# A two-layer decoder trunk on one core: a shared SBUF area at a multiple of 64 bytes, late tiles turned in other banks, step-size rows, weight pairs and x tiles moved

## The chip, the cores and the metric

One NeuronCore of a Trainium2 chip runs the whole program in one launch. The metric is the device time of one execution in microseconds (us); of several runs the median is taken.

## The reference

x is (1, 1024, 1024) in float32. Two layers, each a mixer and a feed-forward network (FFN), then a last norm; every part is normed ahead of itself and added to x.

```python
for layer in range(2):
    h = rmsnorm(x, mix_norm_w[layer])
    x = x + (attn_pool_mixer if layer == 0 else ssd_mixer)(h, ...)
    h = rmsnorm(x, ffn_norm_w[layer])
    x = x + (silu(h @ w_gate) * (h @ w_up)) @ w_down      # hidden 2816
return rmsnorm(x, final_norm_w)
# ssd_mixer: z, x/B/C and dt = h @ w_in; depthwise causal conv of 4 taps and SiLU on x/B/C;
# dt = softplus(dt + bias); a chunked state scan (chunks of 128, 4 groups of 8 heads);
# y * silu(z), RMSNorm by group, @ w_out
```

## The kernel before, in words

**Arithmetic.** Large products run on TensorE in three passes on operands that are split into a high part (`_hi`, copied by ScalarE) and a rest (`_lo`, by GpSimd or VectorE): hi times hi, hi times lo, lo times hi. The FFN's gate and up products and the SSD layer's x/B/C projections use a Strassen-like scheme of seven block products M1 to M7 (`product`, `q_product`), each 3 passes of 4 matmuls of 512 columns (`product_pass`, L2156). M1, M2, M3 and M5 move the normed tokens `xn_hi`, `xn_lo` (M5 of the projections `t1_hi`, `t1_lo`); M6 and M7 move sums of token blocks, `comb_hi` and `comb_lo`, and M4 moves `t4_hi`, `t4_lo`. The order of one pair of column blocks is M1g, M4u of the pair before, M2g, M5g, M6g, M3g, M7g, M1u, M4g, M2u, M5u, M6u, M3u, M7u (g gate or first block, u up or second block); there are 11 pairs in an FFN layer and 5 1/2 in the projections (`NQ` = 6, without a u in the last).

**Where it lies.** SBUF has, in this order, `xres` (the residual x), `xn_hi`, `xn_lo`, 14 units of 4 KB for weights (`unit_at`), small constants (`gconst` with 4,704 bytes in a partition, `small` with 704, `eps`, `neg_sink`), and then the shared area of 48 KB (L168 to L171). `at(name, start, ...)` places a tile in the shared area: comb, t4, the SSD layer's `y_hi`, `y_lo`, `mdec`, `xdt`, `state` and others. The tiles ahead of it end at a multiple of 32 bytes.

**Down projection of the FFN.** 77 slices (7 products of 11), 12 matmuls each; a ring of five places (L293; slice 1 has a sixth) holds the slice's operands, places 0 to 2 in the weight units, places 3 and 4 in the shared area. SyncE's queue issues a slice's loads when TensorE has done the slice five earlier. In layer 0 that queue also loads the first B and C weight blocks (`bc_raw`, at slices 30 and 31) and the first projection pair (slice 55); ScalarE and GpSimd split the former at slices 40 and 44 (`BC_SLICES`). At slices 8 to 19 x tiles come back from DRAM (`parked_x`).

**The projections' start (`q_stage`).** Tokens are normed tile by tile and turned by TensorE: tiles 0 to 3 during the last slices, tiles 4 to 7 by `turn_T(0)` to `turn_T(3)` (L1945) between the B and C sums (`bc_sums`). All four use banks 0 and 1 or 4 and 5 by turns (`nt_banks`), so the third waits until VectorE has read the first. ScalarE's `turn_first` copies a turned tile three times, VectorE's `turn_sums` and `turn_rests` form the sums T1 to T3 and the rests, GpSimd's `turn_lo1` and `turn_t4` the rest of T1 and T4. The second half of the B and C sums needs all four tiles. Each pair's weights are two DMAs of 512-byte rows (`load_q`).

**The end of the projections.** The 32 columns of the step sizes (`dt_rows`, `folds`) run on TensorE between M6g, M3g and M7g of the last pair, into banks 4 and 5; VectorE's `step_sizes` then works out dt, the decays and, between them, the convolution taps (`taps`) of the last two rows, for which TensorE waits ahead of `token_major(0)` and of the z products.

**The scan (`ssd_group`, four groups of eight chunks).** SyncE's queue loads weight pieces, the decay rows `mdec` of each chunk when an earlier chunk's products are done, and in group 0, after piece 5, all eight x tiles (`x_back`), which VectorE needs when it adds the first outputs. The outputs have `y_hi`, `y_lo` as the stationary and `w_hi`, `w_lo` as the moving operand (`rows`-like `out_part`, through `mm3` at L1878 to L1880).

Of the kernel before, what the change touches and what calls it, by code (L numbers as in the profile page):

```python
# [93 lines left out]
def trunk(nc, x, mix_norm_w, ap_w_in, ap_sinks, pool_w, pool_scale, ap_w_out, ssd_w_in, ssd_conv_w,  # L94
# [40 lines left out]
    with ExitStack() as ctx:  # L135
# [31 lines left out]

        shared_at = nc.sbuf_base  # L168
        assert shared_at % 32 == 0
# [162 lines left out]

        def tail_banks(layer, i):
            return turn_banks(layer, TILE_ORDER.index(4 + i))
# [112 lines left out]
        NQ = 6  # L447
        Q_FIRST = FIRST_PAIR
# [12 lines left out]
        assert sorted(ROWS) == [(g, k) for g in range(G) for k in range(NCB)]  # L461

# [10 lines left out]
        def q_bank(m, n):  # L473
# [11 lines left out]
                      for s, n in ((0, "M1u"), (0, "M4g"), (0, "M2u"), (0, "M5u"), (0, "M6u"), (0, "M3u"), (0, "M7u"),  # L485
# [10 lines left out]
        q_val_order = Order([(n, i) for i in range(4) for n in ("T1", "T2", "T3")])  # L496
        q_turn_hi_order = Order([(n, i) for i in range(4) for n in ("B11", "B21")]
                                + [(n, i) for i in range(4) for n in ("V12", "B12", "B22", "T1", "T2")]
                                + [(n, i) for n in ("T3", "T4") for i in range(4)])
        q_turn_lo_order = Order([(n, i) for i in range(4) for n in ("B12", "B22")]  # L500
                                + [("T2", i) for i in range(4)] + [("T3", i) for i in range(1, 4)]
                                + [("T4", i) for i in range(4)])
        q_pool_order = Order([("T1", i) for i in range(4)] + [("T4", i) for i in range(4)] + [("T3", 0)])

        BC_SLICES = (40, 44)
# [93 lines left out]
        x_parked, x_back = [sem("x_parked0"), sem("x_parked1")], sem("x_back")  # L599
# [25 lines left out]
        def _(sp):  # L625
# [53 lines left out]
            def ffn(layer):  # L679
# [60 lines left out]
                for s in range(5, SLICES):  # L740
# [68 lines left out]
            q_stage()  # L809

            def ssd_group(g):
# [43 lines left out]
                for k in range(3, GP):  # L855
# [28 lines left out]
        def _(pool):  # L884
# [138 lines left out]
            def q_stage():  # L1023
# [9 lines left out]
                def q_sum(p, m, n):  # L1033
                    v = wv[m]
                    a11, a12, a21, a22 = v[:, 0:H2, 0:P], v[:, H2:, 0:P], v[:, 0:H2, P:], v[:, H2:, P:]
                    if n == 5:
                        pool.wait_ge(q_loaded[m], 32 * (p + 1))
# [36 lines left out]

                def sums_and_lo(p, m):
# [32 lines left out]
                for p in range(1, NQ):  # L1108
# [5 lines left out]
                    if last:  # L1114
                        pool.wait_ge(wdt_hi_done, 1)
                        pool.memset(f(ones[:, :]), 1.0).then_inc(wdt_split, 1)
                        pool.tensor_tensor(wdt_lo, wdt[:, :, :], f(wdt_hi), ALU.subtract).then_inc(wdt_split, 1)
                        pool.tensor_tensor(fold[0:2 * SH, :], ident[0:2 * SH, 0:SH], ident[0:2 * SH, SH:2 * SH], ALU.add)\
                            .then_inc(wdt_split, 1)
                    else:  # L1120
# [66 lines left out]
        def _(act):  # L1187
# [413 lines left out]
            def q_stage():  # L1601

                def q_hi_of(p, mn):
# [7 lines left out]
                    if n in (1, 2, 4):  # L1611
                        act.wait_ge(q_loaded[m], 32 * (p + 1))
# [16 lines left out]
                def turn_first(i):  # L1629
                    lo_k, hi_k = (nt_banks(4 + i)[:, r, :].rearrange("p (k c) -> p k c", c=P) for r in range(2))  # L1630
# [1776 lines left out]
```

## Time and profile before

| | us |
|---|---|
| median of three runs | 2345.95 |
| lowest and highest | 2344.97, 2352.09 |
| the profiled execution | 2347.72 |
| its span, first to last instruction | 2346.0 |

The page gives busy times of the engines over the span; PE is TensorE, PEld its weight loads, DVE VectorE, ACT ScalarE, POOL GpSimd, SP SyncE. A matmul's own duration is longer than its distance to the next, since they overlap; the distance is read from the starts of successive rows. Times in a timeline are us from the start of the span.

### The profile page before, as it was taken

Reading aid. Unit: us, or ns where it says so; the run is one execution under the profiler, and the core shown is the slowest. Engines: PE = TensorE matmul, PEld = TensorE weight load, DVE = VectorE, ACT = ScalarE, POOL = GpSimd, SP = SyncE. Lnnn points to the kernel's source line nnn. Section 1 sums busy time; section 2 is a strip of 40 time slices with the busy share of each in tenths; the row PEclk is TensorE's granted clock in tenths of the full one; section 3 lists DMA queues with packets and bytes.
Section 4 is the critical chain, followed back from the end, with each engine's and each line's share of the span. In section 5 each row is a group of like instructions: output and inputs, shape, how many; then the busy total and the mean of one; then the engine's idle time right before and its main releaser. Section 6 shows DMA issues by size and latency. Waiting matters only on the chain.

```text
span 2346.0 us, 28965 instructions
## 1 busy us (share of the span) xinstructions
PE 2296.3 (98%) x10698; PEld 1852.1 (79%) x10698; DVE 1313.0 (56%) x1716; ACT 1102.6 (47%) x2017; POOL 1322.6 (56%) x950
## 2 busy tenths in 40 slices
PE   8999999999999999899988999999999999999998
PEld 6876878888888778778867787888878888888887
DVE  7356753232327798645457484848763333335887
ACT  4056543333334446555457373737543333333445
POOL 3234287777764564677723242424388777774654
PEclk9999999999999999999999999999999999999999
DMA  5100323322227754133345232323222323227844
GB/s 159 54 23 16 116 86 107 113 94 109 98 94 285 254 162 158 36 115 110 92 147 179 86 113 81 117 81 108 99 78 93 117 86 117 86 99 267 259 147 157
DMA packets 179127, 281.45 MB, mean 120 GB/s; under 512 B 19360, under 2 KB 112428, under 8 KB 176428
## 3 DMA queue, kind: packets, MB, share of 16 engines
q1 hardware_dynamic: 175404, 267.68, 34.6%
q10 hardware_dynamic: 3584, 11.93, 1.3%
q8 instruction: 86, 1.41, 0.2%
q14 instruction: 53, 0.43, 0.1%
HBM read 209.71 MB, written 69.86 MB: 119 GB/s over the span
## 4 chain that ended last, share of the span: by engine, by line
PE 86%; DVE 4%; POOL 3%; DMA 3%; ACT 2%; issue 2%; SPq 0%; ACTq 0%; POOLq 0%; DVEq 0%
PE ps L2159 41%; PE ps L1878 8%; PE ps L1880 7%; PE ps L1879 7%; PE ps L2249 5%; PE ps L2253 5%; PE ps L2245 5%; PE ps L2536 1%; POOL p_lo L936 1%; POOL p_val L962 1%; PE ps L2528 1%; PE ps L2521 1%; POOL sq L1165 1%; PE ps L2082 1%; PE ps L2115 1%
## 5 line engine op out<-in xcount | busy, mean ns | idle before, releaser
L1015 POOL TENSOR_TENSOR s_lo<-s_val,s_hi 128x512 fp32r<-128x512 f32 x154 | 234.4, 1527 | 202.1 <-ACT s_hi L1528 201.2
L2806 DVE TENSOR_TENSOR xres<-ps,xres 128x512 f32<-128x512 f32 x132 | 90.5, 688 | 431.1 <-PE ps L2159 431.1
L911 POOL TENSOR_TENSOR w_lo<-w_raw,w_hi 128x1024 fp32r<-128x1024 f32 x50 | 119.3, 2387 | 282.1 <-ACT w_hi L1199 235.5
L936 POOL TENSOR_TENSOR p_lo<-p_val,p_hi 128x512 fp32r<-128x512 f32 x176 | 238.3, 1364 | 45.1 <-ACT p_hi L1340 34.0
L1340 ACT ACTIVATE p_hi<-p_val 128x512 fp32r<-128x512 f32 x176 | 110.9, 631 | 310.2 <-POOL p_val L962 310.2
L2159 PE MATMUL ps<-xn_hi,p_hi 128*128 128x512 f32 x704 | 191.1, 393 | 5.4 <-ACT xres L1443 5.4
L2159 PE MATMUL ps<-xn_lo,p_hi 128*128 128x512 f32 x704 | 190.7, 392 | 0.0
L2159 PE MATMUL ps<-xn_hi,p_lo 128*128 128x512 f32 x704 | 188.2, 389 | 0.0
L1528 ACT ACTIVATE s_hi<-s_val 128x512 fp32r<-128x512 f32 x154 | 96.8, 629 | 151.1 <-DMA d_val<-in_w_down 86.8
L1878 PE MATMUL ps<-xn_hi,w_hi 128*128 128x512 f32 x400 | 160.8, 402 | 4.2 <-DVE xres L3017 4.2
L2159 PEld LDWEIGHTS ps<-xn_hi,p_hi 128*128 128x128 f32 x704 | 131.5, 188 | 36.9 <-ACT p_hi L1340 6.2
L1880 PE MATMUL ps<-xn_hi,w_lo 128*128 128x512 f32 x400 | 156.6, 392 | 0.0
L1879 PE MATMUL ps<-xn_lo,w_hi 128*128 128x512 f32 x400 | 156.6, 391 | 0.0
L2159 PEld LDWEIGHTS ps<-xn_lo,p_hi 128*128 128x128 f32 x704 | 132.2, 188 | 29.1
L2159 PEld LDWEIGHTS ps<-xn_hi,p_lo 128*128 128x128 f32 x704 | 132.2, 188 | 28.8
L2249 PE MATMUL ps<-d_lo,s_hi 128*128 128x512 f32 x560 | 152.2, 392 | 0.8 <-DVE d_lo L2858 0.7
L2245 PE MATMUL ps<-d_hi,s_hi 128*128 128x512 f32 x560 | 152.2, 392 | 0.0
L2253 PE MATMUL ps<-d_hi,s_lo 128*128 128x512 f32 x560 | 151.3, 390 | 0.0
L2858 DVE TENSOR_TENSOR d_lo<-rows_v,d_hi 128x512 fp32r<-128x512 f32 x108 | 128.6, 1192 | 23.2 <-ACT d_hi L1531 22.5
L1199 ACT ACTIVATE w_hi<-w_raw 128x1024 fp32r<-128x1024 f32 x48 | 50.1, 1051 | 176.3 <-PE ps L1880 157.1
L1443 ACT ACTIVATE xres<-ps 128x512 f32<-128x512 f32 x132 | 77.9, 592 | 113.2 <-PE ps L2159 113.2
L936 POOL TENSOR_TENSOR p_lo<-wv_g,p_hi 128x512 fp32r<-128x512 f32 x66 | 95.6, 1449 | 57.1 <-ACT p_hi L1340 57.1
(358 smaller groups left out, 5607.3 us busy)
## 6 DMA issues: line engine op xcount, KB each, us to landing
s_val<-hidden SPq DMA_DIRECT2D x154, 256.0 KB, 2.9
hidden<-xres SPq DMA_DIRECT2D x20, 1792.0 KB, 6.6
wv_g<-in_w_gate SPq DMA_DIRECT2D x22, 1024.0 KB, 5.4
wv_u<-in_w_up SPq DMA_DIRECT2D x20, 1024.0 KB, 5.3
d_val<-in_w_down SPq DMA_DIRECT2D x70, 256.0 KB, 4.1
rows_v<-in_w_down SPq DMA_DIRECT2D x64, 256.0 KB, 3.8
mdec<-decay_sums SPq DMA_DIRECT2D x32, 512.0 KB, 4.2
xres<-parked_x SPq DMA_DIRECT2D x24, 512.0 KB, 7.1
```

Of the source, the lines that this page charges most:

```text
L911: pool.tensor_tensor(w_lo[piece.slot][:, :], raw[piece.raw][:, :], f(w_hi[piece.slot][:, :]), ALU.subtract).then_inc(lo_done, 1)
L936: pool.tensor_tensor(p_lo[n][:, :, :], src, f(p_hi[n][:, :, :]), ALU.subtract).then_inc(p_lo_done, 1)
L1015: pool.tensor_tensor(s_lo[i][:, :], s_val[i][:, :], f(s_hi[i][:, :]), ALU.subtract)\
L1340: act.activation(p_hi[n][:, :, :], src, ACT.Copy).then_inc(p_hi_done, 1)
L1878: pe.matmul(dst, l_hi, r_hi, start=first, stop=False, skip_group_check=reopened)
L1879: pe.matmul(dst, l_hi, r_lo, start=False, stop=False, skip_group_check=reopened)
L1880: return pe.matmul(dst, l_lo, r_hi, start=False, stop=last, skip_group_check=reopened)
L2159: ins = pe.matmul(bank, l_[:, k, :], r_[:, k, :], start=first and k == 0, stop=last and k == H2 - 1, skip_group_check=reopened)
L2245: pe.matmul(banks[t_], s_hi[i][:, t_ * P:(t_ + 1) * P], d_hi[i][:, :], start=p == 0, stop=False)
L2249: pe.matmul(banks[t_], s_hi[i][:, t_ * P:(t_ + 1) * P], d_lo[i][:, :], start=False, stop=False)
L2253: pe.matmul(banks[t_], s_lo[i][:, t_ * P:(t_ + 1) * P], d_hi[i][:, :], start=False, stop=False)\
L2858: dve.tensor_tensor(d_lo[i][:, :], down_operand(DOWN[j], p, i), f(d_hi[i][:, :]), ALU.subtract).then_inc(d_lo_done, 1)
```

## The change

The shared area is moved up to a multiple of 64 bytes by a pad of 32. `turn_at` gives the four late tiles banks 0 and 1, 4 and 5, 3 and 7, and 0 and 1 again, and the orders of ScalarE, VectorE and GpSimd go by it (`TURNS` = 0, 2, 1, 3); GpSimd starts its first sums only when three tiles are turned; the B and C sums end in another order. The B and C loads, their splits and the first pair's load come earlier among the down slices. A projection pair whose blocks lie side by side is loaded by one DMA. The step-size rows run ahead of M6g, into banks 6 and 7, with their weights split earlier, and `step_sizes` has the rows' sums and taps at other places. In group 0 the x tiles come back one or two at a time, each with its own semaphore.

```diff
+        if nc.sbuf_base % 64:
+            sb("shared_pad", [P, 8])
         shared_at = nc.sbuf_base
-        assert shared_at % 32 == 0
+        assert shared_at % 64 == 0
...
+        def turn_at(i):
+            return ps[:, 3:8:4, :] if i == 2 else nt_banks(4 + i % 3)
...
-        BC_SLICES = (40, 44)
+        BC_SLICES = (17, 20)
...
-                    if layer == 0 and s in (30, 31):
-                        i = s - 30
+                    if layer == 0 and s in (12, 13):
+                        i = s - 12
...
-                    if layer == 0 and s == 55:
+                    if layer == 0 and s == 26:
                         sp.wait_ge(bc_lo_done, 2)
                         load_q(0, "g")
...
             def load_q(p, m):
-                for h, b in enumerate(q_blocks(g, n)):
-                    sp.dma_start(wv[m][:, :, h * P:(h + 1) * P], blocks[:, :, b, :]).then_inc(q_loaded[m], 16)
+                first, second = q_blocks(g, n)
+                if second == first + 1:
+                    cols = w_in[:, first * P:(first + 2) * P].rearrange("(k p) c -> p k c", p=P)
+                    sp.dma_start(wv[m][:, :, :], cols).then_inc(q_loaded[m], 16)
+                else:
...
+            def load_back(*tiles):
+                for tt in tiles:
+                    sp.dma_start(xres[:, tt, :], parked_x[tt]).then_inc(x_loaded[tt], 16)
...
-                    if g == 0 and k == 5:
+                    if g == 0 and k == 3:
+                        sp.wait_ge(gc_ready, 1)
+                        load_back(0, 1)
+                    if g == 0 and k == 4:
                         store_row(row_at(NQ - 1, "g", 1))
                         store_row(row_at(NQ - 1, "g", 2))
-                        sp.wait_ge(gc_ready, 1)
+                        load_back(2)
+                    if g == 0 and k == 5:
+                        load_back(3)
+                    if g == 0 and k == 6:
                         for i in range(4):
                             sp.wait_ge(row_stored[i], 16 * ((len(ROWS) - 1 - i) // 4 + 1))
-                        for tt in range(NT):
-                            sp.dma_start(xres[:, tt, :], parked_x[tt]).then_inc(x_back, 16)
+                        load_back(4, 5)
+                if g == 0:
+                    load_back(6, 7)
...
+                def step_weights():
+                    pool.wait_ge(wdt_hi_done, 1)
+                    pool.tensor_tensor(wdt_lo, wdt[:, :, :], f(wdt_hi), ALU.subtract).then_inc(wdt_split, 1)
...
                     q_sum(p, m, 7)
+                    if p == NQ - 1:
+                        step_weights()
                     q_lo_of(p, "M7" + m)
 
+                pool.wait_ge(q_turn_full, 3)
                 q_sum(0, "g", 5)
+                turn_lo1(0)
                 q_sum(0, "g", 6)
+                turn_lo1(2)
                 q_sum(0, "g", 3)
+                turn_lo1(1)
+                q_lo_of(0, "M5g")
+                q_lo_of(0, "M6g")
                 q_sum(0, "g", 7)
-                q_lo_of(0, "M5g")
-                turn_lo1(0)
-                q_lo_of(0, "M6g")
-                turn_lo1(1)
-                turn_lo1(2)
                 turn_lo1(3)
...
                 turn_first(0)
+                turn_first(1)
+                turn_first(2)
                 act.wait_ge(x_parked[0], 16 * 4)
                 turn_hi("T1", 0)
                 turn_hi("T2", 0)
-                q_hi_of(0, "M5g")
-                turn_first(1)
+                turn_first(3)
+                turn_hi("T1", 2)
+                turn_hi("T2", 2)
                 turn_hi("T1", 1)
                 turn_hi("T2", 1)
+                q_hi_of(0, "M5g")
                 q_hi_of(0, "M6g")
...
                 turn_T(3)
-                pe.wait_ge(down_added, add_order.count(0, "M3", 3, 4, 1))
                 pe.wait_ge(q_turn_hi, q_turn_hi_order.count(0, "B22", 3))
+                pe.wait_ge(q_turn_lo, q_turn_lo_order.count(0, "B22", 2))
+                pe.wait_ge(q_val_ready, q_val_order.count(0, "T3", 2))
                 bc_sums(0, 1, 0)
                 bc_sums(0, 1, 1)
                 bc_sums(1, 1, 0)
-                bc_sums(1, 1, 1)
                 pe.wait_ge(q_turn_lo, q_turn_lo_order.count(0, "B22", 3))
                 bc_sums(0, 1, 2).then_inc(bc_full, 1)
+                bc_sums(1, 1, 1)
                 bc_sums(1, 1, 2).then_inc(bc_full, 1)
...
                 q_product(p, "M5g")
-                q_product(p, "M6g")
                 pe.wait_ge(wdt_split, 3)
-                pe.wait_ge(taps_done, row_at(p - 1, "u", 2) + 1)
+                pe.wait_ge(taps_done, row_at(p - 1, "u", 1) + 1)
                 dt_rows(0)
                 dt_rows(1).then_inc(dt_rows_full, 1)
+                q_product(p, "M6g")
+                folds()
                 q_product(p, "M3g")
-                folds()
                 q_product(p, "M7g")
...
                 turn_sums(0)
                 turn_rests(0)
                 last_norm()
+                turn_sums(2)
+                turn_rests(2)
                 turn_sums(1)
                 turn_rests(1)
-                turn_rests(2)
-                turn_sums(2)
                 turn_rests(3)
                 turn_sums(3)
...
-                        if g == 0:
-                            dve.wait_ge(x_back, 16 * NT)
+                    if g == 0:
+                        dve.wait_ge(x_loaded[tt], 16 * 3)
```

## Rows read from the trace of the kernel before

**Rows 1.** The cores view: span in us and mean granted clock.

```profile
core 0: 2346.0 us, clock 0.993
```

**Rows 2.** The page's first part: busy us, share of the span, instructions.

```profile
PE 2296.3 (98%) x10698; PEld 1852.1 (79%) x10698; DVE 1313.0 (56%) x1716; ACT 1102.6 (47%) x2017; POOL 1322.6 (56%) x950
```

**Rows 3.** Timeline of TensorE, FFN of layer 0: start, duration, operands, times, wait.

```profile
483.40 1.07 PE L2159 MATMUL ps<-xn_hi,p_hi 128*128 128x512 f32 x4
...
486.12 1.10 PE L2159 MATMUL ps<-comb_hi,p_hi 128*128 128x512 f32 x4
...
488.93 1.09 PE L2159 MATMUL ps<-xn_hi,p_hi 128*128 128x512 f32 x4
...
491.69 1.10 PE L2159 MATMUL ps<-comb_hi,p_hi 128*128 128x512 f32 x4
```

**Rows 4.** Timeline of TensorE, output projection of the second group of the scan.

```profile
1421.09 0.39 PE L1878 MATMUL ps<-w_hi,y_hi 128*128 128x512 f32 x1
...
1423.90 0.40 PE L1878 MATMUL ps<-w_hi,y_hi 128*128 128x512 f32 x1
```

**Rows 5.** Timeline of TensorE, starts of slices 12 to 16, layer 0.

```profile
744.08 1.07 PE L2245 MATMUL ps<-d_hi,s_hi 128*128 128x512 f32 x4
...
746.80 1.09 PE L2245 MATMUL ps<-d_hi,s_hi 128*128 128x512 f32 x4
...
749.57 1.07 PE L2245 MATMUL ps<-d_hi,s_hi 128*128 128x512 f32 x4
...
752.30 1.08 PE L2245 MATMUL ps<-d_hi,s_hi 128*128 128x512 f32 x4
...
755.06 1.07 PE L2245 MATMUL ps<-d_hi,s_hi 128*128 128x512 f32 x4
```

**Rows 6.** Stretches: length, busy us and count by engine, clock, DMA share, GB/s.

```profile
736.00:755.00 19.00, 19.00 (x85) 15.62 (x84) 13.02 (x15) 7.98 (x14) 8.28 (x7) 1.00 1.02 382
```

**Rows 7.** Waits from 795 to 801, and from 822 to 827: total, times, longest.

```profile
PE ps L1878 <- DVE d_lo L2858: 1.4, 1, 1.4
...
PE ps L2249 <- DVE d_lo L2858: 0.7, 1, 0.7
```

**Rows 8.** Timelines of TensorE and GpSimd at the start of the projections.

```profile
949.93 3.75 PE L2317 MATMUL ps<-xn_hi,bc_hi 128*128 128x512 f32 x8 [4.59 <-ACT xn_hi L1635]
...
956.55 2.01 PE L2317 MATMUL ps<-xn_hi,bc_hi 128*128 128x512 f32 x8
...
962.93 1.29 POOL L1030 TENSOR_TENSOR q_lo<-wv_g,q_hi 128x512 fp32r<-128x512 f32 x1 [5.36 <-ACT q_hi L1617]
...
976.29 1.07 PE L2159 MATMUL ps<-t_hi,q_hi 128*128 128x512 f32 x4
```

**Rows 9.** Timeline of SyncE's queue, ScalarE and TensorE in the second projection pair.

```profile
1007.62 1.50 SPq L769 DMA_DIRECT2D wv_u<-in_ssd_w_in  x2
...
1014.38 0.63 ACT L1617 ACTIVATE q_hi<-wv_u 128x512 fp32r<-128x512 f32 x1 [3.87 <-DMA wv_u<-in_ssd_w_in]
...
1018.72 2.05 PE L2159 MATMUL ps<-xn_hi,q_hi 128*128 128x512 f32 x4 [3.37 <-ACT q_tmp22g L1626]
```

**Rows 10.** The page's DMA issues: times, KB each, median us to landing.

```profile
wv_g<-in_w_gate SPq DMA_DIRECT2D x22, 1024.0 KB, 5.4
```

**Rows 11.** Timeline of TensorE between the projections and the scan.

```profile
1203.93 0.49 PE L2483 MATMUL ps<-bc_rows 128*128 128x128 f32 x2 [2.64 <-DVE xres L3017]
...
1209.21 0.80 PE L1878 MATMUL ps<-xn_hi,w_hi 128*128 128x512 f32 x1 [4.24 <-DVE xres L3017]
```

**Rows 12.** Timeline of SyncE's queue, ScalarE and TensorE in the first scan.

```profile
1241.96 3.69 SPq L866 DMA_DIRECT2D xres<-parked_x  x8
...
1247.86 1.02 PE L2521 MATMUL ps<-xds,btok 128*128 128x512 f32 x2
...
1258.38 1.06 ACT L1199 ACTIVATE w_hi<-w_raw 128x1024 fp32r<-128x1024 f32 x1 [10.01 <-DMA w_raw<-in_ssd_w_out]
...
1263.07 2.05 PE L2521 MATMUL ps<-xds,btok 128*128 128x512 f32 x2 [5.84 <-POOL xds L1149]
```

More of the change, by code:

```diff
@@ L447, in trunk @@
         NQ = 6
+        TURNS = (0, 2, 1, 3)
         Q_FIRST = FIRST_PAIR
@@ L461, in trunk, with q_load_count @@
         assert sorted(ROWS) == [(g, k) for g in range(G) for k in range(NCB)]
+        def q_load_count(p, m):
+            return sum(32 if q_pair(q, m)[1] == "bc" else 16 for q in range(p + 1))
         def row_at(p, m, blk):
@@ L767, in load_q @@
                 g, n = q_pair(p, m)
-                for h, b in enumerate(q_blocks(g, n)):
-                    sp.dma_start(wv[m][:, :, h * P:(h + 1) * P], blocks[:, :, b, :]).then_inc(q_loaded[m], 16)
+                first, second = q_blocks(g, n)
[3 more added lines that the diff above has]
+                else:
+                    sp.dma_start(wv[m][:, :, 0:P], blocks[:, :, first, :]).then_inc(q_loaded[m], 16)
+                    sp.dma_start(wv[m][:, :, P:], blocks[:, :, second, :]).then_inc(q_loaded[m], 16)
             def store_row(i):
@@ L1113, in q_stage @@
                     sums_and_lo(p, "g")
[L1114 to L1120, printed above, removed]
+                    if not last:
                         q_lo_of(p, "M1u")
@@ L1629, in turn_first @@
                 def turn_first(i):
-                    lo_k, hi_k = (nt_banks(4 + i)[:, r, :].rearrange("p (k c) -> p k c", c=P) for r in range(2))
+                    lo_k, hi_k = (turn_at(i)[:, r, :].rearrange("p (k c) -> p k c", c=P) for r in range(2))
                     cols = slice(BANK + i * P, BANK + (i + 1) * P)
@@ L1948, in turn_T @@
                     pe.wait_ge(nt_split, i + 3)
-                else:
-                    pe.wait_ge(q_turn_lo, q_turn_lo_order.count(0, "B22", i - 2))
-                    pe.wait_ge(q_val_ready, q_val_order.count(0, "T3", i - 2))
-                transposed(nt_banks(4 + i), xs_n[i % 2]).then_inc(q_turn_full, 1)
+                elif i == 2:
+                    pe.wait_ge(down_added, add_order.count(0, "M3", 3, 4, 1))
+                else:
+                    pe.wait_ge(q_turn_lo, q_turn_lo_order.count(0, "B22", 0))
+                    pe.wait_ge(q_val_ready, q_val_order.count(0, "T3", 0))
+                p = turn_at(i)
+                for k in range(NK):
+                    ins = pe.transpose(p[:, k // H2, k % H2 * P:(k % H2 + 1) * P], xs_n[i % 2][:, k * P:(k + 1) * P], ident[:, :])
+                t.add("tile")
+                ins.then_inc(q_turn_full, 1)
             def split_of(piece):
@@ L2371, in dt_rows @@
                     if k:
-                        pe.matmul(ps[0:SH, 4 + half, :], wdt_hi[:, k, :], xn_lo[:, k, tok], start=False, stop=False,
+                        pe.matmul(ps[0:SH, 6 + half, :], wdt_hi[:, k, :], xn_lo[:, k, tok], start=False, stop=False,
                                   skip_group_check=True)
-                    ins = pe.matmul(ps[0:2 * SH, 4 + half, :], wdt_two[:, k, :], xn_hi[:, k, tok], start=k == 0,
+                    ins = pe.matmul(ps[0:2 * SH, 6 + half, :], wdt_two[:, k, :], xn_hi[:, k, tok], start=k == 0,
                                     stop=k == NK - 1, skip_group_check=True)
                     if k == 0:
-                        pe.matmul(ps[0:SH, 4 + half, :], wdt_hi[:, k, :], xn_lo[:, k, tok], start=False, stop=False,
+                        pe.matmul(ps[0:SH, 6 + half, :], wdt_hi[:, k, :], xn_lo[:, k, tok], start=False, stop=False,
                                   skip_group_check=True)
@@ L2865, in add_down @@
                     if n == "M1":
-                        dve.wait_ge(x_loaded[tt], 16 * (layer + 2))
+                        dve.wait_ge(x_loaded[tt], 16 * (2 + 2 * layer))
                     else:
@@ L2974, in views @@
                 def views(i):
-                    lo_k, hi_k = (nt_banks(4 + i)[:, r, :].rearrange("p (k c) -> p k c", c=P) for r in range(2))
+                    lo_k, hi_k = (turn_at(i)[:, r, :].rearrange("p (k c) -> p k c", c=P) for r in range(2))
                     return lo_k, hi_k, slice(i * P, (i + 1) * P), slice(BANK + i * P, BANK + (i + 1) * P)
@@ L3092, in step_sizes @@
                     .then_inc(dts_v, 1)
-                block_22()
-                dve.wait_ge(dts_a, 1)
+                block_12()
+                dve.wait_ge(dts_a, 2)
                 dve.tensor_scalar(w1[:, :, :], D[2][:, :, :], 1.0, None, ALU.add).then_inc(dts_v, 1)
```

47 lines of the change are left out of this document (24 added, 23 removed).

## The prediction

> **What bounds the kernel now.** First the cores view: one core, 2346.0 us at a granted clock of 0.993 [rows 1]; the runs of this kernel have a median of 2345.95 us, the profiled execution took 2347.72, of which 1.7 lie outside the span. Then the page's busy times: TensorE is busy in 98% of it and every other engine in at most 56% [rows 2], so time can come only from TensorE's own pace or from the few spells in which it waits. The timeline of TensorE shows both. Its pace first: a product is 12 matmuls of 512 columns, and in a run of products without a wait they follow each other at different distances. M5, whose moving operand lies in xn_hi and xn_lo, takes 486.12 - 483.40 = 2.72 us; M6, whose moving operand lies in comb_hi and comb_lo, 2.81; M3, which reads xn again right after M6, 2.76 [rows 3]. Then the waits: some 4.6 us at the first turned tiles, 3.4 in the second projection pair, 2.6 and 4.2 at the end of the projections, 5.8 in the first group's scan [rows 8, 9, 11, 12], most of them followed by matmuls at half rate.
>
> **The alignment.** comb, t4 and y lie in the shared area, which starts 32 bytes past a multiple of 64 (gconst's 4,704 bytes, small's 704 and two slots of 32 ahead of it); xn, the weights and xres start on one. What is slow is a matmul that takes one operand from each side. M6, M7 and M4 do (moving from the shared area): 2.81 against 2.72. The output projections of the SSD layer do with the other operand (stationary y, moving weights): 12 of their matmuls take 1423.90 - 1421.09 = 2.81 [rows 4]. Where both operands lie in the shared area there is no such price, only one for the change over: of the down slices, whose ring has places 3 and 4 in the shared area, place 2 takes 2.72, place 3 2.77, place 4 2.73 and place 0 2.76 [rows 5]. M3 after M6 pays the same change over, 0.04. I take from this that the offset between operands is what costs, and that with the shared area moved to a multiple of 64 every product takes 2.72. Counted out: there are 66 of M6, M7, M4 in each FFN layer and 33 in the projections, 165 in all, each saving 0.09 itself and 0.04 in the product behind it: 21.5. 64 output blocks of 12 matmuls, 0.09 each: 5.8. 154 slices, 0.05 + 0.01 + 0.04 in every five: 3.1. Together 30.4; TensorE is the bound in all these stretches, but in the first pair of each FFN layer it waits anyway, so I take 30, with 33 as the upper end (columns next to other operands of the shared area) and 28 as the lower. For the other engines' work on the shared area the rows show no difference that I could put a number to; I take nothing.
>
> The Trainium skill speaks against this. In "SBUF — State Buffer", Specifications (TRN2), it puts a line of SBUF at 16 bytes; by that a start at a multiple of 32 splits no line, and the move gains nothing. No row here shows why the offset costs; the rows above show that it goes with the area. By that page the sum below would be 30 us smaller, which is its first rival.
>
> **Loads moved earlier in the down projection of layer 0.** Before, the two bc_raw loads come at slices 30 and 31, and right behind them TensorE waits 1.4 us for VectorE, whose data are late; the conversions at slice 40 bring another wait of 0.7 [rows 7]. Both go, 2.1. The loads now come at slices 12 and 13, where the DMA engines are already fully busy (share 1.02 at 382 GB/s [rows 6]): 1 MB more makes everything behind it 1 MB / 382 GB/s = 2.7 us late until the x tiles are through, and the first q pair's load (1 MB) at slice 26 does the same once more. Slices there are ready about 1 us ahead, an estimate, and VectorE's rest, the last part, is needed a third of a slice, 0.9, after the slice's start. So I expect a stall of 2.7 - 1.9 = 0.8 at either place, 1.6 together: 0.5 gained, between 3 lost (both loads late by their whole length, 2 x 2.7 - 2.1) and 2 gained.
>
> **Late tiles.** Before, the turns of tiles 6 and 7 wait for the banks of tiles 4 and 5, ScalarE splits tile 7 last, and TensorE stands 4.59 us until 949.93 [rows 8]; its next 16 matmuls then take 956.55 - 949.93 = 6.62, where at 2.72 for twelve they take 3.63: 3.0 more, at the lower level of the clock, 1.2 GHz. After, tile 6 has banks 3 and 7 and tile 7 takes tile 4's. ScalarE has tile 7 as soon as it is turned (945.3, limited by TensorE's own order) plus three copies of 0.6: 947.1. TensorE then waits 1.8, and I expect it to keep its rate: 2.8 + 3.0 = 5.8 by this alone. But GpSimd now holds its first sum until three tiles are turned, about a product and a half ahead of tile 7 (940.3), where it began as soon as the last slice was done. Behind that wait are queued four sums, four rests of T1, three rests of weights and two T4 sums, 13 operations of 1.28, with two waits (T1 of tile 4 is split only after tile 6's copies, 1.2 late, and T1 of tile 6 only after tile 7's, 2.3 late), then M1g's rest (1.29 [rows 8]): 940.3 + 16.6 + 3.5 + 1.3 = 961.7. TensorE ends the bc sums at about 958 and asks for that rest at 959.8, so it waits 1.9; M2g's rest is four operations further, 966.8, another 2.3. M5g starts at about 973.1 instead of 976.29 [rows 8]: 3.1 gained, 7 if GpSimd keeps up, 1 lost if it is 4 us later than this.
>
> **x pairs loaded whole.** In the second pair ScalarE's queue is held by the split of the u weights, which wait 3.87 us for their load until 1014.38; behind it stands the copy of M5g that releases M3g, so TensorE waits 3.37 and the next matmuls run at half rate (four take 2.05 instead of 1.07) [rows 9]. That load, two DMAs, was issued at 1007.62 and landed 6.7 later; the FFN's loads of the same bytes in one DMA with rows of 1 KB land in 5.4 [rows 10]. So 1.3 sooner, a wait of about 2.1, and if the clock then holds, as I expect after the shorter wait, 2.6 for the 12 or so slow matmuls: 3.9. If it lands no sooner: 0. Later pairs have no such wait, so nothing there.
>
> **Step sizes.** The dt rows move ahead of M6g, so that VectorE's chain behind them starts one product, 2.8, sooner. Taps and the decay sums follow: the waits before 1203.93 (2.64) and 1209.21 (4.24) [rows 11]. The first disappears; the chain then meets the decay sums of TensorE, which aren't sooner, and gives back 0.4. 2.4 gained; the last taps still come after the token-major turn, so one wait of about 4 and its slow matmuls stay. The step weights on GpSimd go in front of M7g's rest (1.2 us), which TensorE wants much later. Between 0 and 4.5.
>
> **x back.** All eight tiles go to the queue at once, 1241.96 to 1245.65; the output weights issued behind them arrive so late that ScalarE waits 10.01 us, the decay rows of the next chunk with them, and TensorE waits 5.84, then runs at half rate (2.05 against 1.02 for two matmuls) [rows 12]: 5.8 + 1.0 + 0.9 for the eight behind them = 7.7. Now at most two tiles stand between two decay loads, each of which waits for the products of a chunk before it is issued; by the rate of [rows 6] 1 MB is through in 2.7. I take 7.3; if the queue stays late by a third, 5.
>
> **Sum.** 30 + 0.5 + 3.1 + 3.9 + 2.4 + 7.3 = 47.2. 2347.7 - 47.2 = 2300.5 by the profiled execution, which is 1.8 over the median: 2299.
>
> **Rivals.** (1) The offset costs nothing: what the rows show comes from where the shared area lies, not from the 32 bytes. For it: no tile outside the area has such an offset, so no row separates the two. Against it: pairs with both operands inside the area are fast [rows 5]. The other items remain, 17.2: 2329. The 16-byte line of "SBUF — State Buffer" in the Trainium skill would give this too. (2) New waits replace the old ones at the projections' start: GpSimd four us later than I have it, and both load moves stall as much as the old ones. The late tiles then give -1 and the loads -3 : 47.2 - 4.1 - 3.5 = 39.6, 2306. For it: GpSimd's start is 11 us later by a wait that wasn't there. (3) The change doesn't do what it says in the scan: two tiles at a time still delay the decay rows and the 7.3 becomes 0: 2306. Against it: eight tiles took 1258.38 - 1245.65 = 12.7 to clear [rows 12], two take a quarter. (4) Slower than before: the changed orders break TensorE's stream into more spells of idleness long enough to drop its clock to 1.2 GHz, in the scan and the projections. A matmul at half rate costs 3.0 / 16 = 0.19 more [rows 8]; to lose the 47 and 7 more takes 284 of them in place of the some 35 that follow the four waits now. Only waits of 3.4 and more are followed by them in these rows, and I see none added.
>
> **How the numbers follow.** Forecast 0.76, (1) 0.11, (2) 0.07, (3) 0.04, (4) 0.02. The likeliest gives 2299. From the bounds: the alignment 28 to 33, loads -3 to 2, tiles -1 to 7, pairs 0 to 4, steps 0 to 4.5, x back 5 to 7.7; not all fall one way, so 12 down and 15 up: 2287 to 2314. That holds (2) and (3) and leaves out (1), (4) and some of the tail. A measurement of this kernel can tell 0.3%, 7 us. All cases but (4) are faster by more: 0.96, with 0.02 for no change and 0.02 for slower.
>
> **What would show it.** In the changed trace M6 and M3 should take 2.72 like M5, and output blocks too; if M6 stays at 2.81, (1) holds. The wait before the second bc half should be about 2 us with no slow matmuls after it, that of the second pair about 2, one wait instead of two at the end of the projections, and no wait of 5 us in the first scan. Stalls near slices 14 to 17 and 27 to 32 would show the moved loads. The prediction is wrong if the products don't speed up, or if TensorE is found waiting in places where it doesn't now.

## The result, and the profile after

The changed kernel takes 2323.25 us (median of 4 runs, 2322.14 to 2324.15) against 2345.59: a ratio of 0.9898, 95% interval 0.988 to 0.9916. The forecast was 2299, its range 2287 to 2314. The direction is right, but 22.3 us came where 47 were expected, and the time lies outside the range.

The profiled execution has a span of 2320.4 us, 25.6 less than before [rows 1]. First the cores view and the page's busy times, the lines that answer [rows 1] and [rows 2]:

```profile
core 0: 2320.4 us, clock 0.997
```

```profile
PE 2281.7 (98%) x10698; PEld 1848.4 (80%) x10698; DVE 1306.5 (56%) x1716; ACT 1103.6 (48%) x2016; POOL 1322.2 (57%) x950
```

TensorE is still busy in 98%. Its busy time fell by 14.6: products at a faster pace, and matmuls that no longer run at half rate. The rest, 11, is waits. Where the 25.6 came from is read by setting the starts of the same matmuls in both traces beside each other (the rows add up to 26.1; 0.5 is lost ahead of the first):

| stage | before | after | gained | forecast |
|---|---|---|---|---|
| FFN of layer 0 and of layer 1, products | 859.7 | 851.0 | 8.7 | 17 |
| down slices, layer 0 | 220.6 | 221.6 | -1.0 | 2.1 |
| down slices, layer 1 | 214.1 | 212.8 | 1.2 | 1.6 |
| B and C sums to the first M5g | 47.3 | 42.7 | 4.6 | 3.1 |
| first M5g to the end of the projections | 221.0 | 218.2 | 2.8 | 8 |
| from there to the scan | 6.7 | 5.4 | 1.3 | 2.4 |
| scan to the first outputs | 80.7 | 72.8 | 7.9 | 7.3 |
| outputs and the other groups | 409.8 | 409.2 | 0.6 | 5.8 |

Before and after are us between the starts. The forecast column is the sum of the prediction, put to the stages (17 is 132 products by 0.13). Three rows carry most of the miss: the FFN, 8.3 short, and the projections and the outputs, 5.2 each. The alignment was to bring all of the first and the last and half of the second; the rest of the second is the pairs' 3.9.

Not all of the FFN's 8.7 is pace: 132 products by 0.04 make 5.3. The other 3.4 go with the wait for ScalarE in the first pair of each layer, in the kernel before

```profile
PE ps L2159 <- ACT xres L1443: 5.4, 2, 2.7
```

and 2.4 for the two after the change (below). No edit touches it, and in layer 0 it stands between 1.0 and 3.0 in the kernels that follow, so a single trace is uncertain by some 3 us here.

This is the timeline of TensorE in the FFN of layer 0, the lines that answer [rows 3] (start, duration, operands, times):

```profile
481.12 1.07 PE L2194 MATMUL ps<-xn_hi,p_hi 128*128 128x512 f32 x4
...
483.84 1.09 PE L2194 MATMUL ps<-comb_hi,p_hi 128*128 128x512 f32 x4
...
486.63 1.08 PE L2194 MATMUL ps<-xn_hi,p_hi 128*128 128x512 f32 x4
...
489.37 1.09 PE L2194 MATMUL ps<-comb_hi,p_hi 128*128 128x512 f32 x4
```

M5 takes 483.84 - 481.12 = 2.72 as before. M6 takes 2.79 (before 2.81) and M3 behind it 2.74 (before 2.76). So the price of a matmul with one operand in the shared area is still there; about a third of it, 0.04 of 0.13 per product, has gone.

The largest waits of TensorE over the whole span, without those of the kernel's start, by what ended them (us in total, times, longest):

```profile
PE ps L1907 <- DVE xres L3053: 4.2, 1, 4.2
PE ps L2194 <- POOL q_lo L1057: 3.3, 2, 1.9
PE ps L2194 <- ACT q_tmp22g L1657: 2.7, 1, 2.7
PE ps L2194 <- ACT xres L1474: 2.4, 2, 1.2
PE ps L2352 <- ACT xn_hi L1666: 1.7, 1, 1.7
PE ps L1907 <- POOL s_lo L1042: 1.4, 1, 1.4
PE ps L2520 <- DVE xres L3053: 1.4, 1, 1.4
```

The 5.84 of the first scan [rows 12] is gone; the turned tiles cost 1.7 instead of 4.59 [rows 8]; the second pair 2.7 instead of 3.37 [rows 9]; of the two waits at the end of the projections the first is 1.4 instead of 2.64 and the second unchanged at 4.2 [rows 11]. New are two waits for GpSimd's rests (3.3) and one of 1.4 for GpSimd in the down slices.

### The profile page after: what moved, and what is told of

It reads as the page before. It is cut to its first block, busy times and chain, and to the rows that moved or that the text cites. A ratio compares the mean times of both kernels' runs of the same rounds, so it can differ in the third digit from the quotient of the medians.

```text
span 2320.4 us, 28957 instructions
## 1 busy us (share of the span) xinstructions
PE 2281.7 (98%) x10698; PEld 1848.4 (80%) x10698; DVE 1306.5 (56%) x1716; ACT 1103.6 (48%) x2016; POOL 1322.2 (57%) x950
## 4 chain that ended last, share of the span: by engine, by line
PE 89%; POOL 3%; DVE 3%; issue 2%; DMA 2%; ACT 1%; SPq 0%; POOLq 0%; ACTq 0%; DVEq 0%
PE ps L2194 42%; PE ps L1907 8%; PE ps L1909 8%; PE ps L1908 8%; PE ps L2284 5%; PE ps L2288 5%; PE ps L2280 5%; PE ps L2572 1%; PE ps L2564 1%; PE ps L2557 1%; PE ps L1930 1%; POOL p_lo L963 1%; POOL sq L1196 1%; PE ps L2117 1%; PE ps L2150 1%
## 5 line engine op out<-in xcount | busy, mean ns | idle before, releaser
L2894 DVE TENSOR_TENSOR d_lo<-rows_v,d_hi 128x512 fp32r<-128x512 f32 x108 | 119.2, 1105 | 26.2 <-ACT d_hi L1562 25.8
```

What stands on the lines that cost most here:

```text
L2894: dve.tensor_tensor(d_lo[i][:, :], down_operand(DOWN[j], p, i), f(d_hi[i][:, :]), ALU.subtract).then_inc(d_lo_done, 1)
```

## What does the offset cost? Six places of the shared area

Theory A: the offset between the two operands costs, as the prediction had it, but 64 bytes is not the unit; with the pad the area still lies 2432 bytes, an odd multiple of 128, past a multiple of 4096 from the weight units. Theory B, the first rival of the prediction: it is where the area lies, and the pad did what can be done.

**The pad alone**, on the kernel before:

```diff
+        sb("shared_pad", [P, 8])
         shared_at = nc.sbuf_base
...
```

> The kernel before with the pad of 32 bytes ahead of the shared area and nothing else. Theory A (the offset between the two operands costs, and the pad took away only a part of it: in the changed kernel M6 still takes 2.79 us against 2.81 before and 2.72 for M5, while the product behind it takes 2.73 instead of 2.76): the same two numbers here, and 10 us less than before, 2335.5. Theory B (the pad does nothing, the products got faster by something else in the change): 2345.5. The forecast that is on record would have had 2315.5.

Measured: 2333.61 us, a ratio of 0.9947 (0.9933 to 0.9962), 12.2 less. M5, M6, M3 take 2.72, 2.79, 2.74 as in the changed kernel:

```profile
482.34 1.07 PE L2160 MATMUL ps<-xn_hi,p_hi 128*128 128x512 f32 x4
...
485.06 1.09 PE L2160 MATMUL ps<-comb_hi,p_hi 128*128 128x512 f32 x4
...
487.85 1.08 PE L2160 MATMUL ps<-xn_hi,p_hi 128*128 128x512 f32 x4
...
490.59 1.09 PE L2160 MATMUL ps<-comb_hi,p_hi 128*128 128x512 f32 x4
```

The pad is what made the products faster, and it is worth 12, not 30.

**A multiple of 512**, on the changed kernel:

```diff
-        if nc.sbuf_base % 64:
-            sb("shared_pad", [P, 8])
+        sb("shared_pad", [P, 40])
...
```

> The changed kernel with a pad of 160 bytes in place of 32, so that the shared area lies at a multiple of 512 bytes from the weight units (2560), where it now lies 2432 from them. Theory A (the offset costs until it is a multiple of 512, as the operands outside the area have among themselves): M6, M7 and M4 take 2.72 us instead of 2.79, the output blocks and the products behind them too, and the time falls by some 18 to 20, to 2304. Theory B (it is where the area lies, and 64 bytes is all that counts): M6 stays at 2.79 and the time at 2323, within 2.

Measured: 2310.74 us, ratio 0.9852 (0.9837 to 0.9866).

**A multiple of 4096**: the constants are placed behind the shared area.

```diff
-        ident = sb("ident", [P, P])
...
         sb("shared", [P, SHARED])
+        ident = sb("ident", [P, P])
...
```

> The changed kernel with the constants (ident, tri, gconst, small, eps, neg_sink) placed behind the shared area instead of ahead of it, so that the area starts right behind the weight units, at a multiple of 4096 bytes from them. Theory A with 512 bytes: the same as with the pad of 160, 2304. Theory A with a larger unit (1024 to 4096 bytes): this one alone has M6 at 2.72 and 2304, and the pad of 160 lies between. Theory B: 2323, M6 at 2.79.

Measured: 2309.27 us, ratio 0.9844 (0.983 to 0.9859): the same as with 512.

**An odd multiple of 64**: a pad of 96, `sb("shared_pad", [P, 24])`.

> The changed kernel with a pad of 96 bytes, so that the shared area lies an odd multiple of 64 bytes from the weight units (2496). Theory A, by steps (the price falls as the offset becomes a multiple of more): between the offset of 32 (M6 2.81) and that of 128 (2.79): M6 at 2.80, time 2323 to 2329. Theory B (a multiple of 64 is all that counts): M6 2.79, 2323 within 2.

Measured: 2325.79 us, ratio 0.9914 (0.9898 to 0.9931). M6 takes 2.80. By the intervals it can't be told from the changed kernel.

**An odd multiple of 256**: a pad of 416, `sb("shared_pad", [P, 104])`.

> The changed kernel with a pad of 416 bytes, so that the shared area lies 2816 bytes from the weight units, a multiple of 256 but not of 512. Known so far: with 2560 (a multiple of 512) M6 takes 2.72 us and the time is 2310.7; with 2432 (a multiple of 128) 2.79 and 2323. Theory A512 (only a multiple of 512, the length of a stationary row, is free): M6 at 2.75 to 2.79, 2316 to 2323. Theory A256 (a multiple of 256 is enough): M6 at 2.72, 2310 to 2312.

Measured: 2308.17 us, ratio 0.9831 (0.9815 to 0.9847). The same stretch of TensorE's timeline as above, of this kernel:

```profile
478.86 1.07 PE L2193 MATMUL ps<-xn_hi,p_hi 128*128 128x512 f32 x4
...
481.58 1.07 PE L2193 MATMUL ps<-comb_hi,p_hi 128*128 128x512 f32 x4
...
484.30 1.07 PE L2193 MATMUL ps<-xn_hi,p_hi 128*128 128x512 f32 x4
...
487.02 1.07 PE L2193 MATMUL ps<-comb_hi,p_hi 128*128 128x512 f32 x4
```

All three distances are 2.72: M6 is as fast as M5, and M3 pays nothing for the change over. A256 holds: of the offsets tried, 512, 256 and 4096 are free, 128, 64 and 32 are not.

**Everything 32 bytes off**: the pad of 160, and one of 32 ahead of xres.

```diff
+        sb("front_pad", [P, 8])
         xres = sb("xres", [P, NT, DM])
...
```

> The changed kernel with the pad of 160 bytes (area at a multiple of 512 from the weight units) and 32 bytes more ahead of everything, so that xn, the weights and the shared area all start 32 past a multiple of 64. Theory relative (what counts is how the two operands lie to each other): M6 and M5 both at 2.72, the time that of the pad of 160, 2310.7 within 2. Theory absolute (each tile's own address must be a multiple of 64 or more): every product gets slower, M5 too, 2.80 for each, 330 products and the slices and output blocks at 0.09 more: some 60 us, 2370.

Measured: 2308.45 us, ratio 0.9836 (0.9821 to 0.9852). Its timeline, where xn, the weights and the shared area all start 32 past a multiple of 64:

```profile
480.49 1.07 PE L2195 MATMUL ps<-xn_hi,p_hi 128*128 128x512 f32 x4
...
483.21 1.07 PE L2195 MATMUL ps<-comb_hi,p_hi 128*128 128x512 f32 x4
...
485.93 1.07 PE L2195 MATMUL ps<-xn_hi,p_hi 128*128 128x512 f32 x4
```

Again 2.72 each. What counts is how the two operands lie to each other: with that kept, a shift of all of them by 32 changes nothing. Theory B and "absolute" fall.

**The whole price**, on the kernel before: a pad of 160 alone.

```diff
+        sb("shared_pad", [P, 40])
         shared_at = nc.sbuf_base
...
```

> The kernel before with a pad of 160 bytes, so that the shared area lies at a multiple of 512 from the weight units, and nothing else of the change. The forecast on record put the price of the offset at 30 us (28 to 33), the pad of 32 took 12 of them. Theory size right (the whole price is what the record counted, only the unit was wrong): 30 us less than before, 2316. Theory cover (part of what TensorE saves comes back as waits for GpSimd, as in the first pair of each FFN layer): 23 to 27 less, 2319 to 2323.

Measured: 2320.0 us, ratio 0.9884 (0.987 to 0.9897), 26.7 less. By the distances of its matmuls of 512 columns (those from 200 to 300 ns), the time over 226.7 ns each fell from 33.2 us in the kernel before to 3.6, so the 30 of the prediction is what TensorE's pace saves; with the pad of 32 it fell to 22.9. Some 3 of the 30 come back in longer distances, waits and matmuls at a slower rate behind them. All waits of TensorE together do not grow (42.1 before, 41.7 here); they move. Among them are:

```profile
PE ps L2522 <- POOL xds L1150: 5.8, 1, 5.8
PE ps L2318 <- ACT xn_hi L1636: 4.6, 1, 4.6
PE ps L2160 <- ACT xres L1444: 4.4, 2, 3.0
...
PE ps L2250 <- DVE d_lo L2859: 1.9, 4, 0.6
```

The waits of the scan and of the turned tiles are those of before. The down slices now wait four times for VectorE's rest where they waited once for 0.7 [rows 7], and these slices (12 to 60 of layer 0) take 1.7 us longer than before although each product in them is faster. The time is the one that theory "cover" gave; the place that it named, GpSimd in the first pair of each FFN layer, is not the one seen. That the slices hold the loss is not shown closely: two traces of one kernel, further below, differ there by 1.4.

## The other parts

**x back in one burst.** The changed kernel with the eight tiles together after piece 5:

```diff
-                        load_back(0, 1)
...
+                    if g == 0 and k == 5:
+                        ...
+                        load_back(*range(NT))
```

> The changed kernel with the eight x tiles loaded at once after piece 5 again, as before the change. Theory on record (they delay the weights and decay rows behind them): the wait of 5.8 us in the first scan comes back with the half rate behind it, 7.4 to 7.9 us, 2331. Rival (the stall came from the later start of the scan or from something else that the change moved): no wait, 2323.

Measured: 2330.39 us, ratio 0.9926 (0.991 to 0.9942). In its trace (SyncE's queue, ScalarE, TensorE) the whole chain of [rows 12] is back:

```profile
1231.77 3.73 SPq L829 DMA_DIRECT2D xres<-parked_x  x8
```

```profile
1247.08 1.06 ACT L1222 ACTIVATE w_hi<-w_raw 128x1024 fp32r<-128x1024 f32 x1 [9.49 <-DMA w_raw<-in_ssd_w_out]
```

```profile
1251.77 2.04 PE L2549 MATMUL ps<-xds,btok 128*128 128x512 f32 x2 [4.73 <-POOL xds L1172]
```

The eight issues, ScalarE's wait of 9.49 and TensorE's of 4.73 with a half-rate pair behind it (2.04 for two). In the changed kernel the same pair of matmuls has no wait and takes 1.02:

```profile
1230.42 0.80 SPq L829 DMA_DIRECT2D xres<-parked_x  x2
```

```profile
1245.42 1.02 PE L2557 MATMUL ps<-xds,btok 128*128 128x512 f32 x2
```

The step on record holds, in place and in size (from the end of the projections to the first outputs: 7.2 longer than in the changed kernel).

**The moved loads.** TensorE's waits in the slices of the changed kernel, 736 to 860:

```profile
PE ps L1907 <- POOL s_lo L1042: 1.4, 1, 1.4
PE ps L2280 <- DVE xres L2906: 1.0, 1, 1.0
PE ps L2280 <- ACT d_hi L1562: 0.9, 1, 0.9
PE ps L2284 <- DVE d_lo L2894: 0.3, 1, 0.3
```

They replace those of [rows 7] and are longer, 3.6 against 2.1. In the timeline the three longest stand at 746.68 (slice 14), 767.91 (slice 21) and 772.61 (slice 22). The first is the one forecast behind the loads of slices 12 and 13; the one forecast behind the load at slice 26 is 0.3 (787.00). The one of 1.4 is not forecast: GpSimd makes the rests of B and C at slices 17 and 20, and a slice's own rest is late behind them. The loads and splits back at their old places:

```diff
-        BC_SLICES = (17, 20)
+        BC_SLICES = (40, 44)
...
-                    if layer == 0 and s in (12, 13):
+                    if layer == 0 and s in (30, 31):
...
-                    if layer == 0 and s == 26:
+                    if layer == 0 and s == 55:
```

> The changed kernel with the B and C loads at slices 30 and 31, their splits at slices 40 and 44 and the first pair's load at slice 55, as before the change. In the changed kernel the slices 12 to 30 of layer 0 hold some 5 us of waits that layer 1 doesn't have, in the kernel before 2.7. Theory move (the moved loads and splits make these waits): the waits at slices 13, 20 and 22 go, the old ones of 1.5 and 0.8 come back, 2 to 3 us faster, 2320 to 2321. Theory on record: 0.5 slower, 2324. Rival crowded (the waits come from the x tiles and would be there anyway): 2 slower, 2325.

Measured: 2323.83 us, ratio 0.9904 (0.9884 to 0.9923): no difference that the time shows. The waits are the old ones:

```profile
PE ps L1907 <- DVE d_lo L2894: 1.3, 1, 1.3
PE ps L2284 <- DVE d_lo L2894: 0.8, 1, 0.8
```

Slices 12 to 60 take 133.7 us against 136.2, 2.5 less, as theory "move" had it; but in this execution the FFN of layer 0, ahead of any of these loads, took 3.2 longer, by its first pair's wait (2.8 instead of 1.1). So a whole time can't decide 2.5. Two faster kernels are set beside each other below.

**Pairs by two DMAs**, as before the change:

```diff
-                if second == first + 1:
+                if False:
...
```

> The changed kernel with every projection pair loaded by two DMAs of 512-byte rows again. In the changed kernel the load of the second pair's u weights landed 6.0 us after its issue, before 6.8; TensorE's wait there is 2.7 with half-rate matmuls behind it, before 3.4. Theory size (the whole pair lands 0.7 sooner and that is all): landing 6.8, wait 3.4, 0.7 slower, 2324. Theory on record: 3.9 slower, 2327. Rival order (the load is no faster by its rows): landing 6.0, wait 2.7, 2323.

Measured: 2325.74 us (2322.45 to 2328.3), ratio 0.9912 (0.9893 to 0.9931), not to be told from the changed kernel. The traces say more. First the changed kernel in the second pair (SyncE's queue, ScalarE, TensorE), the lines that answer [rows 9], then this one:

```profile
999.98 0.43 SPq L782 DMA_DIRECT2D wv_u<-in_ssd_w_in  x1
```

```profile
1006.07 0.63 ACT L1648 ACTIVATE q_hi<-wv_u 128x512 fp32r<-128x512 f32 x1 [3.21 <-DMA wv_u<-in_ssd_w_in]
```

```profile
1010.41 2.05 PE L2194 MATMUL ps<-xn_hi,q_hi 128*128 128x512 f32 x4 [2.74 <-ACT q_tmp22g L1657]
```

```profile
1005.65 0.63 ACT L1648 ACTIVATE q_hi<-wv_u 128x512 fp32r<-128x512 f32 x1 [3.63 <-DMA wv_u<-in_ssd_w_in]
```

```profile
1009.99 1.17 PE L2194 MATMUL ps<-xn_hi,q_hi 128*128 128x512 f32 x4 [3.17 <-ACT q_tmp22g L1657]
```

From its issue to its reader's start the load takes 6.1 us as one DMA and 6.5 as two (issued at 999.14); before the change, 6.8. So the whole load gains 0.4 to 0.7, not 1.3. And the clock did not go by the length of the wait: behind 2.74 the four matmuls take 2.05, half rate, and the granted clock from 1010.4 to 1015.0 is 0.67; behind 3.17 they take 1.17, and the clock from 1010.0 to 1014.6 is 1.00. The time does not show it, since TensorE then waits 1.54 for ScalarE in the next product.

**GpSimd without its wait** for three turned tiles, on the changed kernel:

```diff
-                pool.wait_ge(q_turn_full, 3)
                 q_sum(0, "g", 5)
```

> The changed kernel without the wait of GpSimd for three turned tiles ahead of its first sum. Theory contention (GpSimd's sums and VectorE's norms slow each other: in the kernel before, the norm steps of the late tiles took 1.7 to 2.1 us and GpSimd's sums beside them 2.07 to 2.27, in the changed kernel, where GpSimd waits, 1.28 and 1.29): the norms take 2.1 again, tile 7 comes about 2 us later, TensorE waits some 4 instead of 1.7 ahead of the second half of the B and C sums, and the waits for the rests of M1g and M2g (1.4 and 1.9) go: 2321 to 2326, no gain. Theory late (GpSimd is only late by its wait): the two waits go and nothing comes in their place, 2320.

Measured: 2324.97 us, ratio 0.9904 (0.9887 to 0.9922): no change. GpSimd's timeline:

```profile
925.05 1.30 POOL L1077 TENSOR_TENSOR q_val<-wv_g 128x512 f32<-128x512 f32 x1 [5.31 <-PE ps L1908]
938.03 1.30 POOL L1084 TENSOR_TENSOR t_lo<-t_new,t_hi 128x512 fp32r<-128x512 f32 x1 [11.68 <-ACT t_hi L1675]
```

Only one sum comes earlier; the second operation is a rest of T1, for which GpSimd waits 11.68 for ScalarE. Without the wait GpSimd is as late by the new order of its queue, so neither theory was tested as it was meant. TensorE's waits for the rests of M1g and M2g stay (1.4 and 2.4). That GpSimd and VectorE slow each other is seen in the kernel before: VectorE's norm of a late tile, beside GpSimd's sum,

```profile
930.73 2.07 POOL L1050 TENSOR_TENSOR q_val<-q_val,wv_g 128x512 f32<-128x512 f32 x1
```

```profile
931.77 2.10 DVE L2635 SCALAR_TENSOR_TENSOR xs_n<-xres,small,norm_wp 128x1024 f32<-128x1024 f32 x1
```

and the same norm in the changed kernel, where GpSimd has nothing to do:

```profile
928.44 1.28 DVE L2671 SCALAR_TENSOR_TENSOR xs_n<-xres,small,norm_wp 128x1024 f32<-128x1024 f32 x1
```

2.10 against 1.28. The kernel without GpSimd's wait has both in one trace: a norm beside the one early sum, and the next with GpSimd idle:

```profile
925.74 1.69 DVE L2670 SCALAR_TENSOR_TENSOR xs_n<-xres,small,norm_wp 128x1024 f32<-128x1024 f32 x1
...
927.54 1.28 DVE L2670 SCALAR_TENSOR_TENSOR xs_n<-xres,small,norm_wp 128x1024 f32<-128x1024 f32 x1
```

The Trainium skill has this in "SBUF — State Buffer", section "SBUF: two separate sides": a GpSimd operation that reads SBUF and a VectorE operation with two SBUF inputs lock each other out of a shared pair of ports. The rows agree that the two slow each other, and the prediction missed it.

**GpSimd's queue in TensorE's order**, on the changed kernel:

```diff
                 turn_lo1(3)
+                q_lo_of(0, "M1g")
+                q_lo_of(0, "M2g")
                 q_lo_of(0, "M3g")
                 turn_t4(0)
                 turn_t4(1)
-                q_lo_of(0, "M1g")
+                q_lo_of(0, "M1u")
                 turn_t4(2)
                 turn_t4(3)
+                q_lo_of(0, "M2u")
                 q_lo_of(0, "M7g")
-                q_lo_of(0, "M2g")
...
```

> The changed kernel with GpSimd's queue at the start of the projections put in TensorE's order: the rests of M1g and M2g ahead of the T4 sums and of M3g's and M7g's rests. Theory queue (TensorE waits 1.4 and 1.9 there because GpSimd has other work queued ahead of these rests, not because GpSimd began late): both waits go, 3 us, 2320. Rival (ScalarE's high parts or VectorE's sums are the later ones, or a later rest is late instead): 2323, with a wait in another place.

Measured: 2319.73 us, ratio 0.9887 (0.9869 to 0.9905); the interval overlaps that of the changed kernel, the traces do not. The changed kernel waits twice,

```profile
957.33 1.21 PE L2194 MATMUL ps<-xn_hi,q_lo 128*128 128x512 f32 x4 [1.43 <-POOL q_lo L1057]
...
962.29 1.20 PE L2194 MATMUL ps<-xn_hi,q_lo 128*128 128x512 f32 x4 [1.91 <-POOL q_lo L1057]
```

and this one once and briefly, in M2u:

```profile
963.81 1.19 PE L2195 MATMUL ps<-xn_hi,q_lo 128*128 128x512 f32 x4 [0.43 <-POOL q_lo L1058]
```

From the first product to the first M5g it takes 11.6 us instead of 14.9. Theory "queue" holds.

**A version that beats both**: the area at a multiple of 256, this queue order, and the loads at their old places; then the same once more beside one with the moved loads.

> The kernel with the area at a multiple of 256 from the weight units (2308.2 with the moved loads), the loads of the down projection where they were before the change, and GpSimd's queue in TensorE's order. If both gains hold beside the alignment: 2308.2 - 2.5 - 3 = 2302.7. If the time that the alignment frees has made GpSimd or the queue the bound there: 2305 to 2308.

> The kernel with the area at a multiple of 256, GpSimd's queue in TensorE's order and the loads at their old places once more, beside the one with the moved loads: 2302.3 as before.

> The kernel with the area at a multiple of 256 and GpSimd's queue in TensorE's order, but with the loads of the down projection where the change put them. Theory move (the moved loads and splits cost 2.5 us in the slices): 2.5 slower than with the loads at their old places, 2305. Rival (the moved loads give elsewhere what they take in the slices): the same time as with the loads at their old places, within 1.

Measured: 2302.3 and 2300.58 us with the loads at their old places (ratios 0.9815, 0.9795 to 0.9835, and 0.981, 0.9797 to 0.9823); 2304.09 with the moved loads (0.9817, 0.9804 to 0.9831). The queue order's gain holds beside the alignment: 11.6 us again from the first product to the first M5g, against 14.9 with a multiple of 256 alone. The intervals of the last two overlap; in the traces slices 12 to 60 take 134.2 and 136.7 us, again 2.5 apart. But the other trace of the first of these kernels has 132.8, and the two kernels before the change with a pad alone, of 32 and of 160, have the loads at their old places too and take 135.9 and 136.4, no less than with the moved loads. So beside the rest of the change the moved loads cost some 1 to 4 in the slices; why the old places are no better in the kernels with a pad alone is open, and the whole times do not settle the gain.

## Why the prediction missed, step by step

- **Alignment: 30 forecast, some 12 came (12.2 by the pad alone). This is the miss.** The sum read from the rows was right: 29.6 in the distances, and 26.7 in the time, once the offset is a multiple of 512. The step that failed is the sentence "with the shared area moved to a multiple of 64 every product takes 2.72". No row bore it: all tiles with the full pace lay multiples of 512 bytes from each other, and the 64 was the diff's own number. The rows knew two offsets, 0 (to 512) and 32, and between them I took the end where the price is gone; at 128, where the pad puts the area, M6 still takes 2.79. The bounds, 28 to 33, held only miscounts, not that the unit could be larger, and the first rival had "all or nothing" where the truth was a part. The Trainium skill's line of 16 bytes ("SBUF — State Buffer", Specifications (TRN2)) does not set this price either: multiples of 32, 64 and 128 all cost.
- **Loads: 0.5 forecast, a loss came**, inside the bounds. It is 2.5 by the loads put back on the changed kernel, and 0.2 against the slices of layer 0 with the pad alone (221.4 there). The wait behind the loads of slices 12 and 13 came; the prediction let the conversions of slices 40 and 44 vanish (0.7) and forgot that at 17 and 20 GpSimd has a slice's rest queued behind them (1.4).
- **Late tiles: 3.1 forecast, 4.6 came.** The waits, 1.8, 1.9 and 2.3 forecast, were 1.66, 1.43 and 1.91. The B and C sums behind the first kept their rate. The chain of GpSimd's queue was read rightly: counted from the first B and C sum (928.98 before, 926.04 after), it began 10.8 us in, where the prediction had 11.3. The last turned tile was ready 16.9 us in, where it had 18.1; VectorE's norms took 1.28 and 1.29, with GpSimd idle beside them, where they had taken 1.69 to 2.11.
- **Pairs: 3.9 forecast, some 0.4 came.** The product that holds the wait and the two behind it take 13.09 us, before 14.60; but with the pad alone, and two DMAs, they take 13.44, and with two DMAs in the changed kernel 13.52. The load was 0.4 to 0.7 sooner, not 1.3, and the half rate that was to go with the shorter wait stayed: that only waits of 3.4 and more are followed by it did not hold.
- **Step sizes: 2.4 forecast, 1.3 came.** VectorE's chain did start 2.7 sooner against the end of the projections, but to the taps it took 12.2 us instead of 10.9 (1176.15 to 1188.37; 1189.12 to 1199.97 before), so 1.4 of the first wait is left. The second stayed at 4.2, as forecast.
- **x back: 7.3 forecast, 7.9 in its stage**, and the burst brought back 7.1 (2330.39 against 2323.25).
- **The range.** Its low end lies 12 below the forecast, where the bounds of the terms, all at their best, add up to 11.0.

Without the alignment the forecast was 17.2. Some 10 came by the medians (22.3 without the 12.2 of the pad), 12 to 14 by the single traces. With the alignment at 256 or 512 bytes, the rest unchanged, the kernel takes 2308 to 2311, inside the range though 9 to 12 above the forecast; so it was the unit that put the time outside it, and the smaller terms add to the miss.

## What to carry to other kernels

When a price is read from two sorts of rows, say which values the rows cover, and give every value between them a share of the range: "not aligned costs, aligned doesn't" leaves open aligned to what. Place tiles that TensorE reads together a multiple of 256 bytes apart; a residue of 32 in both did as well here as 0. A queue that falls behind was cured here by its order, not by its start: the rest that TensorE asks for first must stand first.

## What the runs showed of the hardware

- A TensorE matmul of 512 fp32r columns follows the one ahead in 226.7 ns when stationary and moving operand lie a multiple of 256 bytes apart, in 234.6, 233.3 and 232.6 on average when they lie an odd multiple of 32, 64 or 128 apart (FFN of layer 0). Back at an aligned pair it takes about 8 matmuls after an offset of 32, and 3 after 128, to get the pace back (0.04 and 0.02 us). Both operands may lie 32 past a multiple of 64.
- Why the offset costs is not settled by any run here.
- TensorE's rate after a wait is not a matter of its length alone: 2.74 us were followed by half rate (2.05 for four), 3.17 in the same place of another kernel by 1.17. The granted clock of these stretches was 0.67 and 1.00.
- A VectorE norm of 128x1024 with two SBUF inputs took 1.28 us with GpSimd idle and 1.69 to 2.11 beside GpSimd's sums, which then took up to 2.27 instead of 1.3.
